# Attention stages of an encoder layer moved one or two steps earlier in the order of each engine

**Profile.** The page is one execution under the profiler, slowest core; times in us unless marked ns, Lnnn a source line. Parts: engine busy times, 40 slices in busy tenths (PEclk is TensorE's granted clock), DMA queues, the critical chain, the costliest instruction groups (busy, mean ns, idle before and its releaser), DMA issues.

```text
span 3631.2 us, 40818 instructions
## 1 busy us (share of the span) xinstructions
PE 2755.3 (76%) x14008; PEld 2188.2 (60%) x14008; DVE 2221.9 (61%) x5004; ACT 1604.4 (44%) x1836; POOL 2351.5 (65%) x2075
## 2 busy tenths in 40 slices
PE   6999986678788777688887776787887766665676
PEld 3456855557676566577775665576765655554555
DVE  5144148567765678477765686578665784467643
ACT  1121113455554455465554554555554554444444
POOL 3000007776677777766677787766777787777775
PEclk9999998577899998687899996788998985556556
DMA  4224539999999999999999999999999999999998
GB/s 167 97 93 145 179 125 352 345 396 341 332 399 409 409 405 385 396 394 324 343 409 409 409 392 380 398 363 340 386 409 409 409 368 370 377 355 359 357 403 331
DMA packets 350432, 1240.83 MB, mean 342 GB/s; under 512 B 38480, under 2 KB 46160, under 8 KB 349712
## 3 DMA queue, kind: packets, MB, share of 16 engines
q0 software_dynamic: 294912, 1073.87, 77.1%
q1 hardware_dynamic: 34096, 117.94, 8.8%
q10 hardware_dynamic: 21216, 46.40, 3.6%
HBM read 1222.33 MB, written 15.73 MB: 341 GB/s over the span
## 4 chain that ended last, share of the span: by engine, by line
POOL 35%; PE 22%; DMA 17%; issue 12%; DVE 7%; ACT 4%; DVEq 3%; SPq 0%; ACTq 0%; POOLq 0%
POOL rows L319 18%; POOL rows L310 17%; DMA rows<-in_peer_v,ids_peer 14%; PE acc L600 4%; PE m L499 3%; ACT av L1099 3%; PE fA L483 2%; PE m L371 2%; DVE rows L872 2%; PE acc L589 2%; PE fA L523 2%; PE fB L341 1%; PE m L567 1%; DMA rows<-in_peer_u,ids_peer 1%; PE fB L535 1%
## 5 line engine op out<-in xcount | busy, mean ns | idle before, releaser
L600 PE MATMUL acc<-ident,av 128*128 128x128 f32 x8192 | 1436.4, 334 | 758.9 <-ACT av L1099 747.9
L600 PEld LDWEIGHTS acc<-ident,av 128*128 128x128 f32 x8192 | 1184.7, 173 | 1027.8 <-ACT av L1099 961.0
L1099 ACT ACTIVATE av<-rows,coef 128x1024 f32<-128x1024 f32 x1024 | 1166.6, 1146 | 1227.2 <-DMA rows<-in_peer_v,ids_peer 1054.5
L872 DVE CUSTOM_DVE_ANT_0 rows<-rows,hh 128x1024 f32<-128x1024 f32 x1024 | 1240.1, 1222 | 721.9 <-DMA rows<-in_peer_u,ids_peer 710.4
L310 POOL DMA_INDIRECT rows<-in_peer_u,ids_peer x1024 | 1121.4, 1095 | 797.1 <-DVE ids_peer L852 341.3
L319 POOL DMA_INDIRECT rows<-in_peer_v,ids_peer x1024 | 1182.0, 1154 | 317.4 <-issue 280.6
L567 PE MATMUL m<-hT_g,wring 128*128 128x256 f32 x1024 | 250.8, 402 | 1.1 <-ACT hT_g L1061 1.1
L523 PE MATMUL fA<-hT_g,wring 128*128 128x256 f32 x1024 | 230.3, 379 | 0.0
L567 PEld LDWEIGHTS m<-hT_g,wring 128*128 128x128 f32 x1024 | 204.1, 205 | 30.2 <-ACT hT_g L1061 1.5
L523 PEld LDWEIGHTS fA<-hT_g,wring 128*128 128x128 f32 x1024 | 190.7, 190 | 23.9
L499 PEld LDWEIGHTS m<-V,S 128*128 128x128 f32 x1024 | 163.1, 249 | 7.3 <-issue 5.6
(11 more groups left out here) (153 smaller groups left out, 2149.1 us busy)
## 6 DMA issues: line engine op xcount, KB each, us to landing
wring<-in_wstream SPq DMA_DIRECT2D x192, 512.0 KB
ln<-in_dft_seq ACTq DMA_DIRECT2D x32, 512.0 KB, 3.4
rows<-in_peer_u,ids_peer POOLq DMA_INDIRECT x1024, 7.5
rows<-in_peer_v,ids_peer POOLq DMA_INDIRECT x1024, 7.7
hT_g<-in_x SPq DMA_DIRECT2D x8, 512.0 KB, 3.9
hres_spill<-KT ACTq DMA_DIRECT2D x8, 512.0 KB, 2.6
hT_spill<-rows ACTq DMA_DIRECT2D x1, 4096.0 KB, 11.1
wring<-in_wstream SPq DMA_DIRECT2D x16, 256.0 KB
```

The source lines that it names most:

```text
L600: last = mm(acc[:, tok(k)], av[:, i % NAV, tok(k)], ident[:, :], is_transpose=True, start=i % SLOTS == 0 and k % 4 == 0, stop=i % SLOTS == ...
L872: v.tensor_tensor_reduce(out=row, in0=row, in1=h1_peer[:, t, :], scale=1.0, scalar=0.0, op0=ALU.mult, op1=ALU.add, accum_out=dots[:, b, i ...
L1099: s.activation(av[:, i % NAV, :], v_rows[:, ring(g, i, NV), :], ACT.Copy, scale=coef[:, b, i % BATCH:i % BATCH + 1]).then_inc(scaled, 1)
```

**Starting point.**

- median of 3 runs: 3618.05 us (3617.69 to 3633.0)
- profiled execution: 3633.0 us, span 3631.2 us, mean granted clock 0.822
- TensorE matmul busy: 2755.3 us, 76%
- VectorE busy: 2221.9 us, 61%
- ScalarE busy: 1604.4 us, 44%
- GpSimd busy: 2351.5 us, 65%
- DMA moved: 1240.83 MB, mean 342 GB/s
- row gathers: 2048 of 0.5 MB; 77.1% of the 16 DMA engines' span

**Task.**

```python
def attend(blk):                      # 8 blocks of 128 queries, 8 heads, all 1024 keys
    s = einsum('bqhd,bkhd->bhqk', qn, k_nope) + einsum('bqhr,bkr->bhqk', qr, k_rope)
    p = softmax(s, axis=-1)
    return einsum('bhqk,bkhd->bqhd', p, v)
...
y_f = fft2(z over positions and channels).real @ w_fourier
m = sigmoid(g0) * y_a + sigmoid(g1) * y_f
h = layer_norm(ALPHA * h + m @ w_out + b_out)
# channel sublayer: 8 heads x top-16 of 128 x 128 experts = 128 experts for each token
u = take(w_u, expert)                 # rows of 1024 floats
a = gelu(einsum('cd,ced->ce', x, u)) * gate
y = einsum('ce,ced->cd', a, take(w_v, expert))
h = layer_norm(ALPHA * h + y)
```

**Patch.** The step numbers at which the attention stages stand in the three lists are lowered; semaphores, waits, tiles and arithmetic stay. With `a` the first step of a head: query eviction and rotary part on ScalarE and VectorE from `a + 1` to `a` (the step of the query product on TensorE); scores stay at `a + 2`; row maximum from `a + 3` to `a + 2`; exponential from `a + 4` to `a + 3`; transposes of the probabilities from `a + 6` to `a + 5` and their copy from `a + 7` to `a + 5`; product with the values from `a + 9` to `a + 7`; the three stages behind the last head of a tile two steps earlier each.

```diff
--- before.py
+++ after.py
@@ -483,14 +483,14 @@
                             last = mm(fA[:, half * 512:(half + 1) * 512], qT_g[0:QK, h, tok(qt)],
                                       KT[0:QK, h, half * 512:(half + 1) * 512], start=True, stop=True)
                         last.then_inc(scores_ps, 1)
-                    if m == a + 6:
+                    if m == a + 5:
                         pe.wait_ge(probs_sb, g * TILES * H + u + 1)
                         if positive(g * TILES * H + u):
                             pe.wait_ge(probsT_sb, g * TILES * H + u)
                         for k in range(TT):
                             last = tr(fB[:, tok(k)], probs[:, tok(k)])
                         last.then_inc(probsT_ps, 1)
-                    if m == a + 9:
+                    if m == a + 7:
                         pe.wait_ge(probsT_sb, g * TILES * H + u + 1)
                         if h == 0:
                             if positive(g * TILES + qt):
@@ -499,7 +499,7 @@
                             last = mm(m1[:, h * VD:(h + 1) * VD], probsT[:, tok(k)], V[:, k, h * VD:(h + 1) * VD],
                                       start=k == 0, stop=k == TT - 1)
                         last.then_inc(pv_ps, 1)
-                    if h == H - 1 and m == a + 11:
+                    if h == H - 1 and m == a + 9:
                         pe.wait_ge(o_done, g * TILES + qt + 1)
                         if positive(g * TILES + qt):
                             pe.wait_ge(oT_sb, g * TILES + qt)
@@ -745,7 +745,7 @@
                 for u in range(TILES * H):
                     a = A0 + A_PERIOD * u
                     qt, h = divmod(u, H)
-                    if m == a + 1 and qt == 0:
+                    if m == a and qt == 0:
                         dve.wait_ge(q_ps, g * H + h + 1)
                         if h == 0:
                             dve.wait_ge(q_in, 32 * g + 32)
@@ -755,18 +755,18 @@
                         v.tensor_tensor(qT_g[64:96, h, :], prod[64:96, 0, :], prod[64:96, 1, :],
                                         ALU.add).then_inc(q_rope, 1)
                         dve.drain()
-                    if m == a + 3:
+                    if m == a + 2:
                         dve.wait_ge(scores_ps, g * TILES * H + u + 1)
                         v.reduce_max(nmax[:, u % 2:u % 2 + 1], fA[:, :], AX)
                         dve.drain()
                         v.tensor_scalar(nmax[:, u % 2:u % 2 + 1], nmax[:, u % 2:u % 2 + 1], -(QK ** -0.5), None,
                                         ALU.mult).then_inc(row_max, 1)
-                    if m == a + 7:
+                    if m == a + 5:
                         dve.wait_ge(probsT_ps, g * TILES * H + u + 1)
                         if positive(g * TILES * H + u):
                             dve.wait_ge(pv_ps, g * TILES * H + u)
                         v.tensor_copy(probsT, fB[:, :]).then_inc(probsT_sb, 1)
-                    if h == H - 1 and m == a + 10:
+                    if h == H - 1 and m == a + 8:
                         dve.wait_ge(pv_ps, g * TILES * H + u + 1)
                         if positive(g * TILES + qt):
                             dve.wait_ge(oT_ps, g * TILES + qt)
@@ -1020,16 +1020,16 @@
                 for u in range(TILES * H):
                     a = A0 + A_PERIOD * u
                     qt, h = divmod(u, H)
-                    if m == a + 1 and qt == 0:
+                    if m == a and qt == 0:
                         act.wait_ge(q_ps, g * H + h + 1)
                         s.activation(qT_g[0:NOPE, h, :], m0[0:NOPE, 0:GROUP], ACT.Copy).then_inc(q_nope, 1)
-                    if m == a + 4:
+                    if m == a + 3:
                         act.wait_ge(row_max, g * TILES * H + u + 1)
                         if positive(g * TILES * H + u):
                             act.wait_ge(probsT_ps, g * TILES * H + u)
                         s.activation(probs, fA[:, :], ACT.Exp, bias=nmax[:, u % 2:u % 2 + 1], scale=QK ** -0.5,
                                      accum_out=rowsum[:, qt, h:h + 1]).then_inc(probs_sb, 1)
-                    if h == H - 1 and m == a + 12:
+                    if h == H - 1 and m == a + 10:
                         act.wait_ge(oT_ps, g * TILES + qt + 1)
                         s.activation(oT[:, :, tok(qt)], m0[:, :].rearrange("p (c t) -> p c t", c=4),
                                      ACT.Copy).then_inc(oT_sb, 1)
```

**After the run.** Slower: a run takes 1.6% more time than it did.

The changed kernel takes 3677.94 us, median of 4 runs (3662.14 to 3681.0), against 3617.87 us (3601.85 to 3633.0) for the kernel before: ratio 1.0163, 95% interval 1.0121 to 1.0204. It is about 60 us slower, 1.6%, with 1 well outside the interval.

A forecast was written before the change was run, and what follows sets the result against it. Row transfers set a floor of 10.3 us per head in the three expert-row groups; above it, the scores-to-scores chain counts. 38 - 12 + 5 is about 30 us slower: 3648 us, range 3585 to 3700.

The forecast's parts named there:

- a head with a query grows from 10.9 to 12.5 us: Attention beside expert rows, full clock: query product, eviction and a second scaling stand in series; 1.6 us in 24 heads, plus 38.
- heads without a query save about 12 us: Attention beside expert rows: even at full clock; at the lower clock about 0.5 us saved per head, minus 12 over 24.
- a term that the forecast put at nothing without a reason: Ends of the attention stretches: the prediction's sum, 38 - 12 + 5, has no term for them.
- the first group, without expert rows, does not change: First group: TensorE busy 181 of 185 us with the same work, so no change.
- 5 us because VectorE can no longer run a step ahead: VectorE in attention: may no longer run a step ahead of TensorE; 5 us allowed for that.
- The rival, that the lower clock rules attention: Attention: 3.5 us of value products moved under the exponential save about 1 us in each of 48 heads; 3575 us; faster 0.27.
- The two terms of the chain: Attention beside expert rows: plus 38 us for heads with a query, minus 12 us for heads without.
- the two terms put at nothing: First group, forecast as no change, and the ends of the attention stretches, absent from the sum.

**Why the prediction held, and where it was off.**

**The main cause.** The change put the exponential of a head one step earlier in ScalarE's list, in front of that step's scaling of a row and GELU, and the query eviction into the step of its own product. Together they set in one series what used to run side by side: exponential, scaling, eight accumulations, query product, query eviction, next scaling, accumulations. From the first to the ninth exponential, summed over the three groups that overlap the expert rows, the time went from 285.3 to 318.1 us, and row traffic there fell from between 375 and 387 GB/s to between 318 and 331. Either link taken out of the changed kernel brings the attention stretches, 579.9 us before and 623.8 after, back to 582: 582.0 us with the exponential alone put back, 582.4 us with ScalarE's query eviction alone put back. The whole kernels then stand 0.66% and 0.69% above the one before instead of 1.63%. The exponential is the heavier link: early by itself, in the otherwise unchanged kernel, it costs 2.9%; the query eviction early by itself costs 0.4%. That the rest of the change softens an early exponential, from 2.9% to 1.6%, fits the value products moved beside it: over the three groups the stretch from the eighth to the sixteenth exponential, which has no queries, took 368.3 us with the exponential alone early and 311.2 us in the changed kernel, the one before it 281.4 and 282.7 us. No run moved the value products alone.

**Predicted: a head with a query grows from 10.9 to 12.5 us, 1.6 us in 24 heads, 38 us.** Right, in mechanism and in size: 21 of the 24 heads lie between two exponentials of a group, and these went from 245.1 to 282.7 us, 37.6 us or 1.8 each. The two sums themselves were less good than their difference. For an undisturbed head both were too long, by the same error: matmul groups that follow each other start 0.87 us apart, not their busy 1.0 to 1.04 us, and such a head measured 10.1 us before and 11.85 after. The mean of the 21 heads is longer, 11.7 and 13.5 us; many of them hold table loads or run at the lower clock, and the sums for heads with a query had neither.

**Predicted: heads without a query save about 12 us over the three groups.** Right in the main: the eight such heads between exponentials in each group went from 321.1 to 311.2 us in all, 9.8 us less. Single traces of one order differ by several us, but the direction stands: in the changed kernel and in four variants of it they took 99.3 to 104.2 us a group, in the kernel before and in the one with the query eviction alone early 102.9 to 112.0.

**Not in the sum: the ends of the attention stretch.** The attention stretches lost 43.8 us, the sixteen exponentials of each group only 27.8 of it. The other 16.0 us are a term that the forecast put at nothing without a reason. The first query product waits for its data to land. With the query eviction in step 0 instead of 1, ScalarE stands there with one scaling less done. From there to the first exponential it took 26.5 us in three groups instead of 19.7; with the query eviction alone early 26.7, with it alone put back in the changed kernel 18.7, so its place is the cause. The remaining 9.2 us lie between the last exponential, which now stands one step earlier, and the end of the stretch. The same 9.2 us stand in the kernel with the query eviction put back, whose attention is level with before; they are a cost only where the query eviction starts a step earlier too. I had seen this wait in the trace of before (four long waits of the query eviction, 45.0 us, one at the start of each group) and not priced what moving it does.

**Predicted: the first group, without expert rows, does not change.** Wrong. The forecast went by TensorE being busy nearly all the time, 181 of 185 us, with the same work; still the group's layer norm output came at 499.7 us instead of 492.4, 7.3 us later, though its first query eviction came 0.8 us earlier. From that eviction to the layer norm output it took 258.2 to 258.7 us in the three kernels in which TensorE's list was as before, and 264.0 to 274.5 in the five with the changed places of transposes and value products. Some 3 us lie between the first and the sixteenth exponential: 124.3 us in all three, 127.4 in four of the five. Some 2 of them are waits of the Fourier accumulations for VectorE's fold: 0.47, 1.33 and 1.33 us where it was none, 0.48 and 0.47, since the value products, which used to stand between two sets of them, no longer cover the fold. Such a wait after, and the same place before:

```profile
303.46 1.98 PE L589 MATMUL acc<-ln,rows 128*128 128x512 f32 x4 [1.33 <-DVE hh L915]
```

```profile
301.18 1.99 PE L589 MATMUL acc<-ln,rows 128*128 128x512 f32 x4 [0.48 <-DVE hh L915]
```

The other 5 us come at the end of that attention: the last copy of transposed probabilities stands behind the Fourier fold on VectorE, and TensorE waits for it. After, then before:

```profile
371.00 3.67 PE L499 MATMUL m<-V,S 128*128 128x64 f32 x16 [2.72 <-DVE S L768]
...
376.65 9.03 PE L523 MATMUL fA<-hT_g,wring 128*128 128x256 f32 x32
```

```profile
367.23 2.00 PE L499 MATMUL m<-V,S 128*128 128x64 f32 x16 [1.32 <-DVE S L768]
...
370.78 7.07 PE L523 MATMUL fA<-hT_g,wring 128*128 128x256 f32 x32
```

The wait is 1.4 us longer, and the value products and the 32 gate matmuls behind it took 3.6 us more in all. The step that failed is "TensorE is busy, so order does not matter": its order also decides which waits on VectorE are covered. That the places in TensorE's list go with the loss is shown by the runs; which of them brings how much was not isolated.

**Predicted: 5 us because VectorE can no longer run a step ahead.** Not borne out: with row maximum and copy put a step behind TensorE again the changed kernel stayed at 1.0192 of the time before, interval 1.0131 to 1.0252. Nothing came back, though a gain of 5 us by itself could not be told within that interval.

**The rival, that the lower clock rules attention and moving the value products makes the kernel faster.** The value products did get shorter, 164.1 us before and 130.4 after for the same 1024 matmuls. But the accumulations grew from 1436.4 to 1471.9 us, 27.3 us of it in the three attention stretches. The one cancels the other. And with the exponential put back, where the value products are still moved and the chain is gone, attention is level with before and not some 40 us shorter.

**The total.** Forecast 3648 us, +30; measured 3677.94, +60, twice as much. The two terms of the chain came out as forecast; what was missing are the two terms put at nothing, and that the range still held the time is owed to its width. What can be placed: 37.6 - 9.8 + 16.0 + 7.3 = 51 us. The rest, about 9 us, is not placed. One trace for each kernel cannot do better: the two profiled executions differ by only 33.8 us in span, as the one before was 15 us above its median and the one after 11 us below. Outside the attention stretches and the first group the trace after is 17.3 us shorter. Of this 7.6 us lie between the first group's layer norm output and the next group's first query eviction (277.4 us in the trace of before, 267 to 271 in all seven others, with nothing changed there) and 13.3 us behind the last attention stretch, where the eight traces have 1101 to 1116 us. For the same reason the 23 to 26 us by which the two kernels with one link taken out stay above the one before are explained only in part, 5.4 and 7.0 us by the first group.

**The clock and pauses.** How long TensorE had just paused does not tell at which clock it goes on. With the exponential early alone, two sets of eight accumulations stood behind pauses of the same length, 12 us apart, and the windows around them show both levels of the granted clock, 1.00 and 0.50, which are 2.4 and 1.2 GHz:

```profile
1588.38 1.09 PE L600 MATMUL acc<-ident,av 128*128 128x128 f32 x8 [2.94 <-ACT av L1099]
...
1600.24 1.97 PE L600 MATMUL acc<-ident,av 128*128 128x128 f32 x8 [2.95 <-ACT av L1099]
```

```profile
1588.30:1589.40 1.10, 1.02 (x9) 1.02 (x10) 0.06 (x2) 1.07 (x2) 0.94 (x1) 1.00 1.04 421
1600.20:1602.10 1.90, 1.86 (x9) 1.86 (x10) 0.18 (x3) 1.88 (x3) 1.59 (x2) 0.50 1.01 360
```

The Trainium skill, page "TensorE: Matmul & The Clock Gate", section "HAM oscillation — how this bites in real kernels", describes a kernel in which the wait for a transfer in front of each tile made every tile begin at the lower clock. In this kernel only some sets of matmuls behind a pause do.

**What to carry to other kernels.**

When in-order engines share steps, look for the longest wait on each list and ask what stands behind it. Here the row scalings free the row buffers for the next transfers; an exponential or an eviction that must wait for another engine belongs behind the scaling of its step, not ahead of it, even if its own result comes later. Moving a consumer into the step of its producer shortens only the latency; where the stages repeat every four steps, the period is set by the loop of waits, so add up that loop for the new order before moving anything, and put back both links one at a time to see whether they are one chain. And price the ends of a stretch and the stretches without the bottleneck too: a busy engine can still lose a cover for somebody else's wait.

**What the runs showed of the hardware.**

Two moves that cost 14 and 100 us when each is made alone cost 60 us as part of the change, and undoing either one gave back about the same, 34 and 37 us: prices of single moves in a list do not add. Table loads took 1.28 us each, and work on ScalarE began again right at their end (with the exponential early alone a scaling ended at 1600.19 us, the load began at 1600.21 and GELU at 1601.50). The Trainium skill, page "ScalarE: Activation LUTs", section "What ACT_TABLE_LOAD costs", gives about 1283 ns for the load, with which the traces agree, and about 1380 ns of draining on top, which shows here neither in front of the load nor between it and the activation behind it.
